# Scaling the attention probabilities and decaying the samples' states on ScalarE instead of VectorE and GpSimd

## What was changed

The two scalings leave VectorE and become two ScalarE instructions of a new step `norm`; VectorE keeps the reciprocal (`recip`). The decays leave GpSimd and become four ScalarE instructions of a new step `decay`, one slot ahead of `rec`. In the plan, `exp` is put by a loop of its own that runs ahead of the others, so in an odd slot it stands first.

```diff
     for b in range(TS):
+        put(s + 2 * b - 1, "decay", b)
         put(s + 2 * b, "rec", b)
...
         for i in range(H_ATT // 2):
+            put(s + 2 * i + 1, "exp", H_ATT // 2 * grp + i)
+        for i in range(H_ATT // 2):
             h = H_ATT // 2 * grp + i
             put(s + 2 * i, "score", h)
-            put(s + 2 * i + 2, "norm", h)
-            put(s + 2 * i + 1, "exp", h)
+            put(s + 2 * i + 2, "recip", h)
+            put(s + 2 * i + 3, "norm", h)
             put(s + 2 * i + 3, "probs_t", h)
             put(s + 2 * i + 5, "values", h)
...
+            def decay(b):
+                act.wait_ge(a_exp, 1)
+                act.wait_ge(st_in[b % 4], 16 * (b // 4 + 1))
+                for h in range(H_GLA):
+                    st = stream[:, b % 4, h * DV:(h + 1) * DV]
+                    a = act.activation(st, st, ACT.Copy, scale=a_s[:, h, b:b + 1])
+                a.then_inc(decayed, 1)
...
+            def norm(h):
+                act.wait_ge(recip_new, h + 1)
+                one, two, t0 = sm[:, h % 2, 0:P], sm[:, h % 2, P:3 * P], 8 * (h % 2)
+                act.activation(one, one, ACT.Copy, scale=tiny[:, t0 + 6:t0 + 7])
+                act.activation(two, two, ACT.Copy, scale=tiny[:, t0 + 7:t0 + 8]).then_inc(p_new, 1)
...
-            def norm(h):
-
-                one, two, t0 = sm[:, h % 2, 0:P], sm[:, h % 2, P:3 * P], 8 * (h % 2)
+            def recip(h):
+
+                t0 = 8 * (h % 2)
                 dve.wait_ge(e_new, h + 1)
-                link(dve.reciprocal(tiny[:, t0 + 6:t0 + 8], tiny[:, t0 + 4:t0 + 6]))
-                dve.tensor_scalar(one, one, tiny[:, t0 + 6:t0 + 7], None, ALU.mult)
-                dve.tensor_scalar(two, two, tiny[:, t0 + 7:t0 + 8], None, ALU.mult).then_inc(p_new, 1)
+                dve.reciprocal(tiny[:, t0 + 6:t0 + 8], tiny[:, t0 + 4:t0 + 6]).then_inc(recip_new, 1)
...
-            pool.wait_ge(a_exp, 1)
-            for b in range(TS):
-                pool.wait_ge(st_in[b % 4], 16 * (b // 4 + 1))
-                for h in range(H_GLA):
-                    st = stream[:, b % 4, h * DV:(h + 1) * DV]
-                    a = pool.tensor_scalar(st, st, a_s[:, h, b:b + 1], None, ALU.mult)
-                a.then_inc(decayed, 1)
```

More of the change, by code:

```diff
@@ L408, in layer_step @@
         masked, e_new, p_new = sem("masked"), sem("e_new"), sem("p_new")
+        recip_new = sem("recip_new")
         masks_new = sem("masks_new")
@@ L1330, in _ @@
                         state_(arg)
+                    elif step == "decay":
+                        decay(arg)
                     elif step == "rec_out":
@@ L1334, in _ @@
                         exp(arg)
+                    elif step == "norm":
+                        norm(arg)
                     elif step == "probs_t":
@@ L1820, in _ @@
                         score(arg)
-                    elif step == "norm":
-                        norm(arg)
+                    elif step == "recip":
+                        recip(arg)
                     elif step == "s_norm":
```

## What the kernel has to compute

```
s = jnp.where(mask, s, -inf)                     # attention, 16 heads
m = jnp.max(s, axis=-1, keepdims=True)
e = jnp.exp(s - m)
den = jnp.sum(e, axis=-1, keepdims=True)
o = einsum(e / den, v)                           # e / den: the scaling
...
def step(S, inp):                                # gated linear attention, 4 heads x 8 samples
    qt, kt, vt, gt = inp
    S = jnp.exp(gt)[..., None] * S + kt[..., :, None] * vt[..., None, :]
    return S, jnp.einsum("bhk,bhkv->bhv", qt, S)
```

## Baseline

| | |
|---|---|
| time, median of 3 runs | 2107.7 us (2105.04 to 2108.38) |
| time of the profiled execution | 2106.1 us |
| its span, from the first to the last instruction | 2104.3 us |
| TensorE busy | 2059.4 us, 98% of the span |
| VectorE, ScalarE, GpSimd busy | 1176.0, 879.6, 153.1 us |
| granted TensorE clock, mean | 0.991 of full speed |

### Profiler output for the unedited kernel

One profiled execution on the slowest core, in us unless ns is written; L12 is line 12 of the kernel. 1 busy time (PEld: TensorE's weight loads), 2 busy tenths in 40 slices (PEclk: granted clock), 3 DMA queues, 4 the chain that ended last, 5 costly groups with the idle time before them and its releaser, 6 DMA issues.

```text
span 2104.3 us, 40266 instructions
## 1 busy us (share of the span) xinstructions
PE 2059.4 (98%) x16603; PEld 2034.9 (97%) x16603; DVE 1176.0 (56%) x1231; ACT 879.6 (42%) x1013; POOL 153.1 (7%) x93
## 2 busy tenths in 40 slices
PE   8999999999999999999999899999999999999997
PEld 7999999999999999999988799999999999999997
DVE  6555555555444445665599877655555555544443
ACT  6443444444344435443346634443443334434332
POOL 0000000000000001005443550000000000000000
PEclk9999999999999999999999999999999999999998
DMA  6655565555555464548986465565566665665553
GB/s 206 188 179 179 166 193 180 179 179 180 180 181 180 161 201 136 160 131 271 328 264 207 152 194 169 171 193 181 179 180 180 179 180 164 191 183 177 180 174 109
DMA packets 200281, 387.52 MB, mean 184 GB/s; under 512 B 14458, under 2 KB 23364, under 8 KB 199924
## 3 DMA queue, kind: packets, MB, share of 16 engines
q1 hardware_dynamic: 193568, 377.80, 58.3%
q10 hardware_dynamic: 5956, 6.53, 0.9%
q0 software_dynamic: 656, 1.74, 0.2%
HBM read 376.91 MB, written 9.11 MB: 183 GB/s over the span
## 4 chain that ended last, share of the span: by engine, by line
PE 86%; DVE 7%; DMA 2%; ACT 2%; issue 2%; POOL 1%; ACTq 0%; SPq 0%; DVEq 0%
PE g L581 28%; PE g L582 28%; PE g L583 28%; DVE wl L1408 2%; ACT wh L1007 1%; DVE sm L1675 1%; DMA stream<-in_state_gla_dram 0%; DVE atl L1681 0%; DVE dif L1594 0%; DVE am L1617 0%; DVE sc_s L1692 0%; DMA xn<-in_x_prompt_dram 0%; PE g L850 0%; DMA raw<-in_w_out_dram 0%; DMA bcast<-rows_q 0%
## 5 line engine op out<-in xcount | busy, mean ns | idle before, releaser
L1408 DVE TENSOR_TENSOR wl<-raw,wh 128x1024 fp32r<-128x1024 f32 x658 | 814.9, 1248 | 762.2 <-ACT wh L1007 761.8
L1007 ACT ACTIVATE wh<-raw 128x1024 fp32r<-128x1024 f32 x658 | 689.7, 1055 | 866.4 <-PE g L583 829.3
L581 PE MATMUL g<-xh,wh 128*128 128x264 f32 x3584 | 1028.7, 287 | 5.1 <-DVE va L1561 2.6
L582 PE MATMUL g<-xl,wh 128*128 128x264 f32 x3584 | 1021.6, 285 | 0.0
L583 PE MATMUL g<-xh,wl 128*128 128x264 f32 x3584 | 1021.2, 285 | 0.0
L581 PEld LDWEIGHTS g<-xh,wh 128*128 128x128 f32 x3584 | 678.8, 189 | 10.8 <-issue 8.2
L582 PEld LDWEIGHTS g<-xl,wh 128*128 128x128 f32 x3584 | 677.5, 189 | 0.3
L583 PEld LDWEIGHTS g<-xh,wl 128*128 128x128 f32 x3584 | 676.1, 189 | 0.0
L581 PE MATMUL g<-uh,wh 128*128 128x264 f32 x1408 | 400.9, 285 | 0.0
L582 PE MATMUL g<-ul,wh 128*128 128x264 f32 x1408 | 400.6, 284 | 0.0
L583 PE MATMUL g<-uh,wl 128*128 128x264 f32 x1408 | 400.5, 284 | 0.0
(11 more groups left out here) (242 smaller groups left out, 1146.3 us busy)
## 6 DMA issues: line engine op xcount, KB each, us to landing
raw<-in_w_ffn_in_dram SPq DMA_DIRECT2D x352, 512.0 KB, 4.4
raw<-in_w_ffn_out_dram SPq DMA_DIRECT2D x176, 512.0 KB, 4.1
raw<-in_w_in_dram SPq DMA_DIRECT2D x96, 512.0 KB, 4.1
raw<-in_w_out_dram SPq DMA_DIRECT2D x32, 512.0 KB, 5.1
stream<-in_state_gla_dram SPq DMA_DIRECT2D x8, 512.0 KB, 7.4
bcast<-rows_v SPq DMA_DIRECT2D x8, 512.0 KB, 8.0
out_dram<-stream ACTq DMA_DIRECT2D x8, 512.0 KB, 6.8
stream<-in_cache_att_k_dram SPq DMA_DIRECT2D x8, 512.0 KB, 7.6
```

What stands on the lines that cost most here:

```text
L581: pe.matmul(out(n), hi, a, start=first and k == 0, stop=False)
L582: pe.matmul(out(n), hi, b, start=False, stop=False)
L1007: act.activation(dst, src, ACT.Copy).then_inc(hi_done, 1)
L1408: dve.tensor_tensor(dst, src, h.bitcast(F32), ALU.subtract).then_inc(lo_done, 1)
```

## A guess before measuring

TensorE was taken to set the time, with 98% of the span and VectorE late in places. Waits of +12.1 us and clock of +3 gave +15.1, so 2122 us, slower by 8 to 25 us (chance 0.76).

## Timing with the edit

About level: a run takes 0.46% more time than it did.

The changed kernel takes 2117.9 us (median of 6 runs, 2114.7 to 2123.4), where the kernel before takes 2108.0 in the same comparison (6 runs, 2103.2 to 2111.8): a ratio of 1.0046, with a 95% interval of 1.0029 to 1.0063. That is about 10 us slower, in a range of 6 to 13. The forecast was 2122, slower by 8 to 25 us.

A forecast was written before the change was run, and what follows sets the result against it.

The forecast's parts named there:

- The tail: At the transposes of heads 1 to 15: TensorE stands still 1.34 us a head while ScalarE copies and scales, 20.1 us.
- The longer tails: Extra waits at the transposes of heads 8, 9 and 10 to 14 and for late `masked`, together +5.3 us.
- Head 0: Transposes start at 1059.1, not 1056.05, behind a `nat` copy, its store and head 1's exponential: +3.1 us.
- table loads: Heads 10 to 14: each exponential's table load of 1.28 us now stands ahead of TensorE's transposes: +1.5 us.
- late maxima: `masked` late because L1666 meets GpSimd's instruction, with exponential, values' copy and scalings queued behind: +1.5 us.
- The decays: 32 scaled copies on ScalarE, 1.6 us for each sample, 13 us in all: 0 us of time, ends -0.3 and +2.
- What is absorbed: TensorE's 6.6 us of waits for VectorE's tiles at a block's end shrink as VectorE is freer: -4.5 us.
- The sum: TensorE's waits together: 20.1 + 3.1 - 11.9 + 5.3 - 4.5 = +12.1 us, before +3 for granted clock.
- The clock: Five pauses of 2.4 to 3.1 us at heads 0, 1, 3, 8, 9 cost clock: +3 us, ends -7.0 and +17.5.
- (a): VectorE stays late at the end, pauses of 3 to 6 us stay at heads 11 to 15: 2135 us, chance 0.14.
- (b): VectorE's relief and TensorE's new stalls at the transposes cancel, +1 us: 2109 us, chance 0.06.
- (c): Stall at the transposes much shorter, 0.7 us a head: about 10 us lower, 2098 us, chance 0.04.

The follow-up runs named there:

- cut kernels: GpSimd's products of the samples' cached keys and values cut from 1024 to 64 columns, in the kernel before (2086.2 us) and in the changed kernel (2111.7 us).
- extra copy: The changed kernel with one more ScalarE copy of 128x128 ahead of each head's two scalings: 2123.9 us, 1.0075 to the kernel before.
- three close relatives: Changed kernel with decays left on GpSimd 2120.2 us, with the exponential last 2118.6, with scalings last one slot earlier and decays on GpSimd 2100.9.

## Review

### Why the prediction was right

**The tail.** Right, in kind and size. 16 waits, all released by ScalarE's second scaling, as said. I added up 1.34 us a head, of which 0.06 is an overlap of matmuls that is lost and stands in no wait; the heads with nothing special wait 1.25 (odd) and 1.39 (even) for the other 1.28. The terms: 0.04 from L821's end to the copy, 0.41 or 0.28 to the first scaling (0.31 taken), 0.31, 0.49, and 0.14. The cut kernels and the extra copy show that this stretch, and no lateness of VectorE, is what TensorE waits for at all heads but the last.

**The longer tails.** Head 0: +3.1 forecast, 2.88 measured. Head 8 1.5 over the tail (1.3 forecast), head 9 1.0 (1.0 forecast). The table loads at heads 10 to 14 (1.5 forecast) and the late maxima (1.5) came together to 0.8, most of it at head 11 (1.87). Head 15 has 1.0 (2.27), which I hadn't listed: ScalarE reached the copy of the values 0.8 us after their product, held up by the split of the linear attention's output and two high parts. With 19.7 us for the plain tails (eight heads of 1.25, seven of 1.39) it is 26.9 - 19.7 - 2.9 = 4.3 for 5.3: a term mis-sized by 1.0 us.

**The decays.** Right: 0 forecast, 0.9989 with them alone, and four take 1.69 us for the 1.6 counted.

**What is absorbed.** 4.5 forecast, and the waits for the tiles of the mixer's blocks fell by 4.8. Two waits of 1.7 us in all for the tiles of the next projection (L1587), where before stood 0.2, take 1.5 of that back.

**The sum.** By the lists of waits it is 19.7 + 2.9 - 11.9 + 4.3 - 3.3 = +11.7 us for a forecast of +12.1. The medians lie 9.9 us apart, the two profiled spans 12.8. What put the forecast 4 us above the measured time is mostly the term of the clock.

**The clock.** Not confirmed. I said +3 us, from five pauses of 2.4 to 3.1 us at heads 0, 1, 3, 8 and 9. Three of them came (2.88, 2.87 and 2.29 us at heads 0, 8 and 9); heads 1 and 3 wait 1.25. Two more windows of the changed kernel:

```profile
1110.00:1155.00 45.00, 37.14 (x263) 32.88 (x262) 28.23 (x53) 24.54 (x57) 10.40 (x4) 0.96 0.56 175
1155.00:1230.00 75.00, 65.36 (x443) 59.65 (x442) 58.13 (x83) 52.08 (x91) 36.97 (x15) 0.91 0.48 149
```

The pause of 2.88 us at head 0 is followed by clock 1.00 to 1110 us, so such a pause does not always bring the lower level of 1.2 GHz. It can: the changed kernel with GpSimd's products cut has the same pause, 2.87 us until 1058.5, and this behind it:

```profile
1059.00:1063.00 4.00, 4.00 (x23) 4.00 (x22) 1.30 (x2) 1.44 (x2) 0.52 (x2) 0.59 1.06 407
```

So the runs leave open when such a pause costs clock. 1.8 us are lost from 1110 to 1155, 6.8 to 1230, and 1.5 in the decays' stretch (0.98), where the cut kernel before, with the decays on GpSimd, has 0.98 too. That is 10 us for 7.0, the forecast's +3, but at most the 1.8 lie where it put them; and in the first 60 us, where nothing was changed, this run has 1.00 and that of before 0.94, which takes 3.6 us off again. Over all runs the mean granted clock is 0.9915 in the changed kernel (6 runs) and 0.9915 to 0.9918 in the three groups of runs of the kernel before. So the clock is no part of the difference of the full kernels. Between the two cut kernels it is (0.9932 for 0.9958, some 5 us): my +3 was not without ground, but where the kernel before loses clock at its own pauses too, it does not show.

**The rivals.** The late VectorE of (a) was real, but only at one place late in the program, and not in every kernel: 2.27 us at head 15 in the changed kernel, 8.7, 9.3 and 9.7 us in three close relatives. Had the changed kernel's run met it too, that is 7 us more, some 2125 and not 2135. (b) and (c) fell with the tail. (c)'s direction, less work for VectorE, was sound: with ScalarE's order right the same work is 14 us faster than before, some 8 us over what the kernel before takes with GpSimd's products cut. There the Trainium skill's advice (Perfetto Trace Analysis, "Optimizing Scalar/DVE Operations", offload to ScalarE when VectorE is saturated) holds in this case, at 0.9932; the trace of the changed kernel shows that it holds only with a place in the queue where the operands are ready.

### What to carry to other kernels

When work moves to another engine, look first at what stands directly ahead of it in that engine's order, and who releases that: here two copies of 0.4 and 0.5 us a head cost 25.5 us, by the pair of cut kernels, because they stood behind a copy that waits for TensorE's last step before it needs them. Then look at what is queued behind the moved work, for it takes over its waits: the same scalings one slot earlier held up a PSUM bank by 5 us until they were put last. An engine that is busy 43% of the time, and idle (2.04 us at head 4) just before the copy that the new instructions stand behind, is the sign that its order, and not its load, is the price.

### What the runs showed of the hardware

- VectorE's products of 128x264 with both inputs in SBUF (the split of the linear attention) took 1.71 us for four when they began 1.6 us ahead of GpSimd's products, and 7.14 us when GpSimd's began 0.14 us behind their start: 0.49 us for the first of the four, which had begun alone, and 2.15 to 2.57 for each of the others. The reciprocal of 128x2 took 148 to 166 ns in every run, while the scaling of 128x2 took up to 2400 beside the same GpSimd work. The Trainium skill, SBUF — State Buffer, "Who interferes with whom", says that the order of issue, not the shape, decides who is blocked; the first pair of figures agrees. Among the instructions that can take the pair of ports it names the scaling by a scalar, and not the reciprocal; the second pair agrees.
- A plain ScalarE copy of 128x128 takes 0.31 us and the next instruction follows after 0.20 to 0.22; with a scale per partition it is 0.39 and 0.29 to 0.31.
- A pause of TensorE of 2.9 us between busy stretches (head 0) left the granted clock at 1.00 in the changed kernel, and was followed by 0.59 over 4 us in the same kernel with GpSimd's products cut, while in the kernel with the scalings ahead of the values' copy it was 0.57 from 1059 to 1063 us, around the end of the pause at 1059.5.
